# Prompt attention: the value products of the unit three steps back move from the step's end to directly behind the scores

**Profile.** The page is one execution under the profiler, slowest core; times in us unless marked ns, Lnnn a source line. Parts: engine busy times, 40 slices in busy tenths (PEclk is TensorE's granted clock), DMA queues, the critical chain, the costliest instruction groups (busy, mean ns, idle before and its releaser), DMA issues.

```text
span 1236.8 us, 19650 instructions
## 1 busy us (share of the span) xinstructions
PE 1211.6 (98%) x6846; PEld 949.6 (77%) x6846; DVE 694.5 (56%) x1524; ACT 324.6 (26%) x736; POOL 278.7 (23%) x444
## 2 busy tenths in 40 slices
PE   7999999999999999999999999999999999999999
PEld 6887657877788667666788886788888888888887
DVE  6866355765565451151388705268777888863331
ACT  3422523544444421121121025122122121210000
POOL 6541002343433623333340100221010010100000
PEclk9999999999999999999999999999999999999999
DMA  6532475332334799897613620122222222402240
GB/s 234 202 123 85 141 261 185 90 86 77 102 97 147 230 355 339 274 358 254 223 36 136 257 101 18 52 68 86 86 74 84 81 85 86 147 16 94 94 161 19
DMA packets 83636, 174.59 MB, mean 141 GB/s; under 512 B 11377, under 2 KB 49074, under 8 KB 82642
## 3 DMA queue, kind: packets, MB, share of 16 engines
q1 hardware_dynamic: 67810, 123.79, 30.0%
q10 hardware_dynamic: 11568, 39.06, 8.6%
q0 software_dynamic: 4160, 10.49, 2.5%
HBM read 163.21 MB, written 10.09 MB: 140 GB/s over the span
## 4 chain that ended last, share of the span: by engine, by line
PE 88%; DVE 4%; SPq 2%; issue 2%; ACT 2%; DMA 2%; POOL 0%; ACTq 0%; DVEq 0%; POOLq 0%
PE ps L2973 20%; PE ps L3010 11%; PE ps L1870 9%; PE ps L661 7%; PE ps L2679 6%; PE ps L1336 5%; PE ps L2780 4%; PE ps L2692 4%; PE ps L754 3%; PE ps L1239 2%; PE ps L1267 2%; PE ps L650 1%; PE ps L1253 1%; PE ps L2833 1%; PE ps L653 1%
## 5 line engine op out<-in xcount | busy, mean ns | idle before, releaser
L2973 PE MATMUL ps<-arena 128*128 128x272 f32 x1120 | 257.1, 392 | 0.7 <-DVE arena L3342 0.7
L2973 PEld LDWEIGHTS ps<-arena 128*128 128x128 f32 x1120 | 212.7, 190 | 44.9 <-DVE arena L3342 1.1
L1870 PE MATMUL ps<-arena 128*128 128x272 f32 x512 | 121.9, 395 | 0.5 <-PE ps L1970 0.5
L3010 PE MATMUL ps<-arena 128*128 128x272 f32 x528 | 121.8, 392 | 0.0
L1870 PEld LDWEIGHTS ps<-arena 128*128 128x128 f32 x512 | 95.8, 190 | 27.0 <-issue 8.3
L3010 PEld LDWEIGHTS ps<-arena 128*128 128x128 f32 x528 | 100.3, 190 | 20.7
L1336 PEld LDWEIGHTS ps<-arena 128*128 128x128 f32 x768 | 88.2, 192 | 12.9 <-issue 12.4
L1336 PE MATMUL ps<-arena 128*128 128x128 f32 (+1 forms) x768 | 93.8, 279 | 3.0 <-DVE arena L1464 1.8
L661 PE MATMUL ps<-arena 128*128 128x272 f32 x392 | 91.4, 394 | 0.0
L661 PEld LDWEIGHTS ps<-arena 128*128 128x128 f32 x392 | 74.1, 190 | 16.4 <-issue 1.5
L2627 ACT ACTIVATE arena<-arena 128x560 f32<-128x560 f32 x44 | 35.3, 848 | 159.7 <-DVE arena L3357 152.9
(11 more groups left out here) (396 smaller groups left out, 1853.8 us busy)
## 6 DMA issues: line engine op xcount, KB each, us to landing
arena<-in_w_close SPq DMA_DIRECT2D x68, 512.0 KB, 3.5
arena<-in_pages_cmp SPq DMA_DIRECT2D x128, 128.0 KB, 2.1
arena<-in_past_va ACTq DMA_DIRECT2D x6, 2048.0 KB, 12.4
arena<-in_w_down SPq DMA_DIRECT2D x16, 704.0 KB, 5.9
arena<-in_past_ka ACTq DMA_DIRECT2D x6, 1792.0 KB, 11.4
arena<-in_w_close ACTq DMA_DIRECT2D x16, 512.0 KB, 6.8
arena<-in_w_proj SPq DMA_DIRECT2D x15, 512.0 KB, 3.5
arena<-in_pages_ks SPq DMA_DIRECT2D x96, 64.0 KB, 3.8
```

The costliest lines, as they stand in the source:

```text
L1870: last_one = pe.matmul(ps[:, gate_bank(q), 0:HALF], ring[:, n % CLOSE_RING, k * P:(k + 1) * P], m.h[:, k, half * HALF:(half + 1) * HALF], ...
L2973: last = pe.matmul(ps[:, bank(f, i), 0:HALF], w[:, k * P:(k + 1) * P], halved[:, rhs, k, :], start=(k == 0), stop=(k == 3))
L3010: last = pe.matmul(ps[:, down_bank(i, j), 0:HALF], w[:, k * P:(k + 1) * P], rhs[:, k, :], start=(k == 0), stop=(k == KH - 1))
```

**Starting point.**

| what | value |
|---|---|
| median of 3 runs | 1239.92 us (1239.75 to 1241.35) |
| profiled execution, span | 1236.8 us |
| PE busy | 1211.6 us (98%) |
| DVE busy | 694.5 us (56%) |
| ACT busy | 324.6 us (26%) |
| chain that ended last | PE 88%, DVE 4%, ACT 2% |
| scores, L1239 | first start 198.7 us, last start 414.7 us |
| value products, L1267 | first start 209.8 us, last start 425.7 us |
| granted PE clock | 9 tenths or more in every slice of the page |

**Task.**

```python
s = jnp.einsum('nqhrd,nkhd->nhrqk', qblk, kb).astype(jnp.float32) * scale
p, lse = softmax_stats(s, mask)
o = jnp.einsum('nhrqk,nkhd->nqhrd', p.astype(vb.dtype), vb)
```

**Modification.** In each step the call of `values(t - 3)` stands directly behind `scores(t)`, ahead of the page products, the gate matmuls and the turn, instead of at the end of the step. Step 13, which had its own call between the turn of the compressed scores and the turn of the unit, loses it. Nothing else is changed; the other engines keep their instructions and their order.

```diff
             for t in range(first, last):
                 if t < U:
                     scores(t)
+                if 0 <= t - 3 < U:
+                    values(t - 3)
                 if t in (1, 2):
                     pe.wait_ge(m.val_out, m.NVAL - 2 + t)
                 if t == P_SMALL:
...
                 if t == C_TURN + 1:
                     cmp_turn()
-                    values(t - 3)
                     turn(t - 2)
                     continue
                 if 0 <= t - 2 < U:
                     turn(t - 2)
-                if 0 <= t - 3 < U:
-                    values(t - 3)
                 if t == P_PROJ - 1:
                     prompt_project(0)
```

**After the run.** The edit cost 2.2% of the run time.

The changed kernel takes 1268.62 us in the median (1268.17 to 1268.85), the kernel before 1239.84 us beside it. The ratio is 1.0225, with a 95% interval from 1.021 to 1.024. The predicted time was 1249.7 us, with a range from 1243 to 1256 us: the direction was forecast, the size was not.

What follows compares the result with a forecast made beforehand. PE was taken to bound the kernel, busy for 98% of the span. Losses of 7.5, 2.5, about 0.8 and about 1 us, less perhaps 2 us back, gave +9.8 us: 1249.7 us, range 1243 to 1256 us.

Steps and rivals of the forecast that it cites:

- The limit: Whole kernel: PE, busy for 98% of the span, stays the limit after the change, so +9.8 us reaches the end.
- The long waits of steps 23, 43 and 47: After these steps without page products, PE idles until ACT's copy ends behind wide exponentials: 3 x 2.5 = 7.5 us.
- stand idle, and do the page products afterwards: After step 23's scores: PE idle from 309.40 to 311.89, 2.5 us, with page products following instead of covering the copy.
- In an ordinary step this is nearly free: Ordinary steps: copy ends at 314.67, about when scores of 0.70 us started behind the turn at 313.83 would end.
- small waits: Small waits of PE elsewhere in the kernel: about 1 us lost.
- The five narrower steps without products: Five other steps without page products, with narrower scores, shorter evictions and exponentials: 0.5 us each, 2.5 us.
- the emptying pipeline: End of the pipeline: loses about 0.8 us, one copy that a value product covered before.
- The 2 us back: Page products, now starting later: perhaps 2 us of waits for their evictions come back as a gain.
- The way to the other side: Waits move ACT and DVE ahead so later ones vanish; tile shape changes cost less: about 1237 us; faster 0.08.

**Why the prediction had the direction right and the size wrong.**

The main cause of the 28.8 us: PE does its matmuls in order, and the value products directly behind the scores wait for ACT's copy of turned probabilities, in 37 waits of 25.5 us together (2.5 us in five waits before). The page products and gate matmuls, which need no copy and had covered it, stand behind and can't start. With the values put behind these products, but still ahead of the turn, the waits were 4.3 us and the kernel took 1245.65 us, 23.0 us less than with the change. Part of these 23.0 us is a lower PE clock behind the longest waits, worth 8.4 us: with matmuls of no use in the idle time, and nothing else changed, the kernel took 1260.25 us. In the profiles, 23.0 us of waits on the copy added (25.5 less 2.5 us), 8.8 us of slower matmuls and 0.8 us by which the turn waited longer for another copy, less 3.9 us of waits of the page work for DVE that are gone, make 28.7 us. The medians are 28.8 us apart, the profiled executions 30.0 us; by an estimate the 1.3 us left over lie in the 23 steps with a wait of 0.25 or 0.26 us, most of which are 0.32 us longer than before.

- **The limit.** That PE bounds this stretch and its waits reach the end was right: waits and slow matmuls account for all but about 1 us of the difference.
- **The long waits of steps 23, 43 and 47, 2.5 us each** (felt by the values one step later). They measured 2.54, 2.54 and 2.44 us, 7.5 us together, as predicted. The chain behind them, widest scores, late eviction, exponentials, copy, is in the trace. But it is not the only one: with the copy put ahead of the exponentials on ACT, the kernel took 1255.54 us and these waits were still 1.69, 1.69 and 0.67 us. In the first two the copy then stood behind a tanh that waited 1.28 us for GpSimd.
- **The missed long wait.** The prediction looked for steps without page products in the five-step cycle only. The start of the pipeline has one too: step 3, also of the widest scores, has no page products either, and in step 4 PE waited 4.45 us, the longest of all. The chain is the same, only later: DVE begins to evict these scores at 212.05, 2.4 us after they were made, the exponentials start at 213.39, and the copy ends at 215.38.
- **The step that failed most: that PE would "stand idle, and do the page products afterwards", priced at the idle time alone.** This leaves the matmuls behind a wait at their old speed. The products and gates behind the four long waits took 6.08, 4.95, 5.04 and 6.43 us instead of 3.84, 3.84, 3.93 and 3.93 us, and the four values 1.12 us instead of 0.66 us, at a granted clock of 0.59 to 0.72: 8.8 us from these rows, 8.4 us by the kernel with PE kept busy. The Trainium skill, "TensorE: Matmul & The Clock Gate", section "HAM oscillation — how this bites in real kernels", tells of a kernel whose groups of matmuls each start at the low clock because PE idles before them on DMA. The trace of the changed kernel agrees behind its four longest waits, with ACT in place of DMA.
- **"In an ordinary step this is nearly free"** failed too. The prediction's own figures have the copy end at 314.67, 0.14 us behind scores that end at 313.83 + 0.70, and it took this for nothing. In the changed kernel the scores of 0.70 us end 0.21 us ahead of the copy, and PE stands idle for 0.26 us; 23 steps pay 0.25 or 0.26 us, 5.9 us in all, where the prediction had about 1 us for small waits. The five narrower steps without products and the emptying pipeline were set at 3.3 us; the ten waits between 0.33 and 1.42 us come to 7.6 us. With the values early in all steps but the four long ones the kernel took 1249.48 us, 8.9 us over before.
- **The 2 us back** from waits of the page products for evictions came, and were 3.9 us: all of these waits are gone.
- **The way to the other side**, 1237 us by later waits that vanish and cheaper changes of tile shape, did not come: the 3.9 us are small beside 25.5 us of new waits.

The Trainium skill, "TensorE: Matmul & The Clock Gate", section "Step-by-step: what each phase is for", says that matmuls stay in program order and only weight loads are pulled ahead. The trace agrees: in step 24 the first product starts at 324.66, behind values that began at 323.61 after 2.54 us of waiting.

**What to carry to other kernels.**

On an engine that executes in order, place an operation that waits for another engine behind the independent work that can cover the wait, not ahead of it; the distance is to be read in each step's widths and order, in the filling and emptying steps too, and not in the typical step alone. Price an idle stretch of PE as the idle time and, if the granted clock falls behind it, the longer matmuls too (here 8.8 us on 12.0 us of long waits). A small wait that returns in 23 of 48 steps adds up: here 5.9 us, more than two of 2.5 us.

**What was not expected of the hardware.**

The clock does not follow the length of one wait alone. With the values directly behind the scores in four steps only, the same 2.54 us of waiting left the products behind it at 5.47 us (3.84 us at full clock) in one step and the gate matmuls at 3.93 us, full clock, in another. With the copy ahead of the exponentials, two waits of 1.69 us ended alike: 5.47 us in one step, 3.93 us in the other.

It can also fall without a wait. In the run with the values behind the products, PE worked, by the trace, without a gap through 3.66 us of small matmuls (the compressed scores, L1309, 31 columns and 64 rows each), and yet the products after them were granted 0.53 and took 3.65 us; the same products took 2.05 us in the kernel before, at full clock. The two stretches of that run, with length, busy time and count of instructions of PE, PEld, DVE, ACT and POOL, granted clock, DMA share and GB/s:

```profile
229.90:233.50 3.60, 3.60 (x66) 3.54 (x62) 2.63 (x9) 1.52 (x4) 0.00 (x0) 1.00 0.00 0
233.50:237.10 3.60, 3.60 (x20) 3.36 (x18) 2.44 (x3) 0.00 (x0) 0.00 (x0) 0.53 0.00 0
```

Two other kernels had it too: 3.59 us for these products with PE kept busy, 3.58 us with the copy moved forward on ACT. In the changed kernel and the two with the values early in a part of the steps they took 2.05 us. It also differs between executions of one kernel: with the values behind the products, three of five executions had a mean granted clock of 1.000 and took 1245.17 to 1245.65 us, two had 0.998 and took 1246.79 and 1247.22 us; eight of the kernel before ranged from 1.000 (1238.56 us) to 0.997 (1241.55 us). What decides between the two outcomes was not tried.
